# Attention and merge without a barrier between them, and three changes of order in a decoder layer on eight cores

## The edit

Attention's barrier is gone: each engine goes from its last attention unit to merge step 0 under waits of its own. TensorE and ScalarE take merge steps 0 and 1 inside the last turns of attention. Buffers that clashed change places (merge and embedding temporaries to 78 KB, two accumulators to 190 KB). VectorE does its first 8 merge steps ahead of its wait for layer-norm and router constants. GpSimd and SyncE start the loads of the next stage when the tiles that they overwrite are free. In the turns, `turn_half(j, 0)` comes earlier, and the embeddings of a turn are split in two pairs. The last group is routed in turn 18 ahead of that turn's embeddings, and ranked and placed between its two pairs. In the expert loop GpSimd's wait for evacuated rows, the scatter and `load_down` now stand ahead of `load_gate_up`.

```diff
-        etmp = [[R(190 + 4 * j + 2 * q, 2) for q in range(2)] for j in range(2)]
+        etmp = [[R(78 + 4 * j + 2 * q, 2) for q in range(2)] for j in range(2)]
+        M0 = 2
...
@@ TensorE
+            def merge_step(it):
+                if it == 0:
+                    pe.wait_ge(s_e[0], NU)
+                    pe.wait_ge(s_e[1], NU)
...
+                    if bi == 3 and it % 16 == 0:
+                        pe.wait_ge(s_ao, 15 + it // 16)
...
-            stage_end(pe, 2)
+                if it >= NU and it - NU < M0:
+                    merge_step(it - NU)
...
-            for it in range(8):
+            for it in range(M0, 8):
                 merge_step(it)
...
+                if i in (7, 11, 15):
+                    rank((i - 7) // 4)
+                if i == 18:
+                    rank(3)
...
@@ ScalarE
-            stage_end(act, 2)
...
+                if NU + 1 <= it and it - NU - 1 < M0:
+                    merge_step(it - NU - 1)
@@ VectorE
-            stage_end(dve, 2)
...
+            for it in range(8):
+                merge_step(it)
             dve.wait_ge(s_lnp, 32)
             dve.wait_ge(s_ecst, 16 * 4)
...
+                if i == 18:
+                    route(3)
+                for it in range(4 * (i - LP), 4 * (i - LP) + 2):
+                    if i >= LP:
+                        embed(it)
...
@@ GpSimd
-            stage_end(pool, 2)
+            pool.wait_ge(s_z[0], NU)
+            pool.wait_ge(s_z[1], NU)
             pool.dma_start(out=wau_bf.rearrange("p k n -> p (k n)"), in_=wau_d).then_inc(s_gw[3], 16)
+            pool.wait_ge(s_al, NU)
+            pool.wait_ge(s_ae, NU)
             pool.dma_start(out=gw[2].rearrange("p k n -> p (k n)"), in_=win_d[5]).then_inc(s_gw[4], 16)
...
+                if i == 18:
+                    place(3)
...
-                if 1 <= n <= NTL:
-                    nxt = n - 1 + (2 if n == 1 or tiles[n - 1][0] == "o" else 4)
-                    if n == 1:
-                        nxt = 3
-                    if nxt < NTL:
-                        pool.wait_ge(s_eu, 2 * n)
-                        load_gate_up(nxt)
                 if n >= 2:
                     m = n - 2
...
                     nxt = 3 if m == 0 else m + (2 if tiles[m][0] == "o" else 4)
                     if nxt < NTL:
                         load_down(nxt)
+                if 1 <= n <= NTL:
+                    nxt = n - 1 + (2 if n == 1 or tiles[n - 1][0] == "o" else 4)
+                    if n == 1:
+                        nxt = 3
+                    if nxt < NTL:
+                        pool.wait_ge(s_eu, 2 * n)
+                        load_gate_up(nxt)
...
@@ SyncE
-            sp.wait_ge(s_bar, 8)
+            sp.wait_ge(s_o, NU)
             sp.dma_start(out=g_bc, in_=ln1g_d.partition_broadcast(128)).then_inc(s_lnp, 16)
```

More of the change, by code:

```diff
@@ L261, in build @@
         hT = [R(204, 1.25, BF16).rearrange("p (k n) -> p k n", k=4), R(160.5, 1.25, BF16).rearrange("p (k n) -> p k n", k=4)]
-        tailT = [R(190 + 2 * j, 2, BF16).rearrange("p (k n) -> p k n", k=8) for j in range(2)]
+        tailT = [R(78 + 2 * j, 2, BF16).rearrange("p (k n) -> p k n", k=8) for j in range(2)]
         yo = [R(198, 4), R(22, 4), R(26, 4)]
@@ L383, in _ @@
             pe.wait_ge(s_cb, 16 * 2)
+            def merge_step(it):
+                tc, pr, cc = merge_steps[it]
+                c = pr * 4 + cc
+                if it == 0:
+                    pe.wait_ge(s_e[0], NU)
+                    pe.wait_ge(s_e[1], NU)
+                for bi in range(2):
+                    if it < 8 and cc == 0:
+                        pe.wait_ge(s_gw[(0, 1, 4, 5)[2 * pr + bi]], 16)
+                    if it >= 1:
+                        pe.wait_ge(s_sig, 2 * it + bi - 1)
+                    for k in range(8):
+                        t = pe.matmul(bank(bi), lhsT=gw[2 * pr + bi][:, k, cc * 128:(cc + 1) * 128], rhs=XT[tc][:, k, :], start=(k == 0), stop=(k == 7))
+                    t.then_inc(s_mpe, 1)
+                for bi, wsb, src in ((2, wpu_bf, PO), (3, wau_bf, AO)):
+                    if it == 0:
+                        pe.wait_ge(s_gw[bi], 16)
+                    if bi == 3 and it % 16 == 0:
+                        pe.wait_ge(s_ao, 15 + it // 16)
+                    if it >= 1:
+                        pe.wait_ge(s_mul, 2 * it + bi - 3)
+                    for k in range(4):
+                        t = pe.matmul(bank(bi), lhsT=wsb[:, k, c * 128:(c + 1) * 128], rhs=src[tc][:, k, :], start=(k == 0), stop=(k == 3))
+                    t.then_inc(s_mpe, 1)
             for it in range(-1, NU + 3):
@@ L454, in turn_half, with rank, embed @@
                 t.then_inc(s_t, 1)
-            for it in range(8):
+            for it in range(M0, 8):
                 merge_step(it)
+            def rank(b4):
+                pe.wait_ge(s_log, min(4 * b4 + 5, NT))
+                pe.wait_ge(s_m, b4 + 1)
+                if b4 >= 1:
+                    pe.wait_ge(s_mc, b4)
+                for u in range(4):
+                    o_ = bank(7)[:, 256 + 32 * u:288 + 32 * u]
+                    t = pe.matmul(o_, lhsT=mask01, rhs=Mb[:, u, :], start=True, stop=(u == 0 and b4 == 0))
+                    for w in range(u):
+                        t = pe.matmul(o_, lhsT=ones_bf, rhs=Mb[:, w, :], start=False, stop=(w == u - 1 and b4 == 0))
+                    if b4 >= 1:
+                        t = pe.matmul(o_, lhsT=ones_bf, rhs=Mc[:, 0:32], start=False, stop=True)
+                t.then_inc(s_rank, 1)
+            def embed(it):
+                q, hh = it // 2, it % 2
+                gb_, pb_ = 2 * (it % 2), 2 * (it % 2) + 1
+                if it == 0:
+                    pe.wait_ge(s_pgld, 16 * 3)
+                    pe.wait_ge(s_sig, 2 * NM)
+                    pe.wait_ge(s_mul, 2 * NM)
+                if hh == 0:
+                    pe.wait_ge(s_xt1, 2 * q + 2)
+                if it >= 2:
+                    pe.wait_ge(s_isg, it - 1)
+                    pe.wait_ge(s_imul, it - 1)
+                for k in range(8):
+                    t = pe.matmul(bank(gb_), lhsT=XR[q][:, k, :], rhs=wpg_bf[:, k, hh * 512:(hh + 1) * 512],
+                                  start=(k == 0), stop=(k == 7))
+                t.then_inc(s_ig, 1)
+                for k in range(2):
+                    t = pe.matmul(bank(pb_), lhsT=pT[:, k, q * 128:(q + 1) * 128], rhs=wpp_bf[:, k, hh * 512:(hh + 1) * 512],
+                                  start=(k == 0), stop=(k == 1))
+                t.then_inc(s_ip, 1)
             pe.wait_ge(s_wold, 16)
@@ L505, in _ @@
                     pe.matmul(bank(7)[:, 448:480], lhsT=ones_bf, rhs=Mc[:, 0:32], start=True, stop=True).then_inc(s_cnt, 1)
-                for it in range(4 * (i - LP), 4 * (i - LP) + 4):
+                for it in range(4 * (i - LP) + 2, 4 * (i - LP) + 4):
                     if i >= LP:
[L508 to L526, removed]
+                        embed(it)
             pe.wait_ge(s_idb, 1)
-            stage_end(pe, 3)
+            stage_end(pe, 2)
             def rows_down(m, gi):
@@ L624, in _, with merge_step @@
             stage_end(act, 1)
+            def merge_step(it):
+                if it == 0:
+                    act.wait_ge(s_z[0], NU)
+                    act.wait_ge(s_z[1], NU)
+                for bi in range(2):
+                    act.wait_ge(s_mpe, 4 * it + bi + 1)
+                    if it >= 2 and bi == 0:
+                        act.wait_ge(s_mg, it - 1)
+                    act.activation(out=etmp[it % 2][bi], in_=bank(bi), func=AF.Sigmoid).then_inc(s_sig, 1)
             for it in range(NU + 4):
@@ L668, in turn_half, with route, embed @@
                 act.copy(out=XR[j][:, 4 * hh:4 * hh + 4, :], in_=bank(6).rearrange("p (k n) -> p k n", k=4)).then_inc(s_xt1, 1)
-            for it in range(8):
+            for it in range(M0, 8):
                 merge_step(it)
+            def route(b4):
+                act.wait_ge(s_rt, RT_N * b4 + 2)
+                act.activation(out=v_gs, in_=v_gs, func=AF.Sigmoid).then_inc(s_rs, 1)
+                act.wait_ge(s_rt, RT_N * b4 + 20)
+                act.activation(out=v_w1, in_=v_w1, func=AF.Sigmoid).then_inc(s_rs, 1)
+            def embed(it):
+                act.wait_ge(s_ig, it + 1)
+                if it >= 2:
+                    act.wait_ge(s_imul, it - 1)
+                else:
+                    act.wait_ge(s_mg, NM)
+                act.activation(out=sgb[it % 2], in_=bank(2 * (it % 2)), func=AF.Sigmoid).then_inc(s_isg, 1)
             for i in range(NI):
@@ L685, in _ @@
                     act.activation(out=sqj, in_=ACC[i], func=AF.Square, bias=st[:, i, 1:2], accum_out=st[:, i, 2:3]).then_inc(s_sq, 1)
-                if 0 <= j < NT:
-                    turn_half(j, 0)
                 if 8 + 2 * i + 1 < NM:
                     merge_step(8 + 2 * i + 1)
+                for it in range(4 * (i - LP), 4 * (i - LP) + 2):
+                    if i >= LP:
```

(134 more changed lines are left out.)

180 lines of the change are left out of this document (51 added, 129 removed).

## What the kernel has to compute

```python
proj = x @ w_in[i]                      # pool | q | k | v | gate_pool | gate_attn
pool_out = pool_mixer(u_pool, w_pool[i], pool_scale[i])
attn_out = stick_breaking_attention(q, k, v)
merged = gates[:, :, 0] * (pool_out @ w_pu[i]) + gates[:, :, 1] * (attn_out @ w_au[i])
x = layer_norm(DEEPNORM_ALPHA * x + merged @ w_o[i], ln1_g[i], ln1_b[i])
moe_out = hierarchical_moe(x, ...)      # 1 of 4 groups, 2 of its 8 experts, SwiGLU experts of width 512
ple = jax.nn.sigmoid(x @ w_pg[i]) * (p[i] @ w_pp[i])
x = layer_norm(DEEPNORM_ALPHA * x + moe_out + ple, ln2_g[i], ln2_b[i])
```

## Baseline

| | before |
|---|---|
| time, median of 3 runs (lowest to highest) | 1761.23 us (1757.04 to 1772.11) |
| the profiled execution: its time, span of its slowest core | 1779.44 us, 1777.9 us |
| spans of the 8 cores | 1681.4 to 1777.9 us |
| PE, DVE, ACT, POOL busy | 71%, 44%, 38%, 34% of the span |
| chain that ended last | PE 37%, DMA 22%, issue 13%, DVE 12% |
| in that chain: DMA arena<-wd,arena / x1rows<-arena | 7% / 4% |
| PE's waits for down weights of overflow tiles in the expert stage | 54.5 us, 9 times |

### Its profile

The page is one execution under the profiler, slowest core; times in us unless marked ns, Lnnn a source line. Parts: engine busy times, 40 slices in busy tenths (PEclk is TensorE's granted clock), DMA queues, the critical chain, the costliest instruction groups (busy, mean ns, idle before and its releaser), DMA issues.

```text
span 1777.9 us, 27419 instructions; the slowest of 8 cores (1681.4 to 1777.9 us)
## 1 busy us (share of the span) xinstructions
PE 1256.8 (71%) x8725; PEld 710.5 (40%) x8725; DVE 782.7 (44%) x1221; ACT 674.5 (38%) x1079; POOL 607.4 (34%) x635
## 2 busy tenths in 40 slices
PE   5997766666664599879678655779788888888300
PEld 2442222222221245445344244556556656656200
DVE  0727888888882234445352421222222222322144
ACT  1356777777772134233332111222222222222133
POOL 4120000000000144343546532455454545544443
PEclk9999789898897799989788877889899989989755
DMA  9967999999945799957775179877788678777598
GB/s 144 146 78 85 114 109 107 117 108 119 107 62 90 141 149 126 128 79 113 143 104 116 44 154 257 186 187 232 206 206 193 227 197 214 208 215 174 119 245 226
DMA packets 73305, 265.51 MB, mean 149 GB/s; under 512 B 37002, under 2 KB 38794, under 8 KB 55824
## 3 DMA queue, kind: packets, MB, share of 16 engines
q0 software_dynamic: 46816, 169.94, 63.7%
q1 hardware_dynamic: 26352, 93.82, 15.9%
HBM read 553.68 MB, written 120.13 MB: 379 GB/s over the span
## 4 chain that ended last, share of the span: by engine, by line
PE 37%; DMA 22%; issue 13%; DVE 12%; ACT 6%; another core or an unknown queue 4%; POOL 3%; SPq 1%; DVEq 1%; ACTq 0%; POOLq 0%
PE ps L540 7%; DMA arena<-wd,arena 7%; PE ps L577 5%; PE ps L379 5%; DMA arena<-yrows 5%; PE ps L584 4%; DMA x1rows<-arena 4%; DVE arena L831 4%; PE ps L436 3%; PE ps L520 3%; DVE arena L834 3%; DVE arena L822 2%; DMA arena<-pay 2%; PE ps L444 2%
## 5 line engine op out<-in xcount | busy, mean ns | idle before, releaser
L540 PE MATMUL ps<-arena 128*128 128x512 bf16 (+1 forms) x760 | 205.3, 419 | 62.4 <-DMA arena<-wd,arena 54.5
L584 PE MATMUL ps<-arena 128*128 128x160 bf16 (+1 forms) x2016 | 156.7, 229 | 27.8 <-issue 19.2
L577 PE MATMUL ps<-arena 128*128 128x160 bf16 (+1 forms) x2016 | 158.2, 232 | 14.5 <-issue 9.8
L1062 DVE TENSOR_TENSOR arena<-ps,arena 128x320 bf16<-128x320 f32 (+1 forms) x126 | 57.7, 458 | 247.0 <-PE ps L584 124.5
L577 PEld LDWEIGHTS ps<-arena 128*128 128x128 bf16 x2016 | 138.4, 101 | 51.5 <-issue 38.6
L584 PEld LDWEIGHTS ps<-arena 128*128 128x128 bf16 x2016 | 135.4, 99 | 33.9 <-issue 32.8
L395 PE MATMUL ps<-arena 128*128 128x512 bf16 (+1 forms) x320 | 112.4, 412 | 40.4 <-ACT arena L637 25.0
L540 PEld LDWEIGHTS ps<-arena 128*128 128x128 bf16 (+1 forms) x760 | 73.9, 104 | 150.5 <-issue 93.5
L420 PE MATMUL ps<-arena 128*128 128x512 bf16 (+1 forms) x160 | 60.6, 404 | 100.5 <-ACT arena L656 100.3
L1114 POOL DMA_DIRECT2D wcp<-wg x22 | 11.6, 529 | 336.2 <-DMA wcp<-wd 293.4
L436 PE MATMUL ps<-arena 128*128 128x512 bf16 x512 | 124.5, 399 | 1.4 <-ACTq L343 1.4
(11 more groups left out here) (201 smaller groups left out, 2273.1 us busy)
## 6 DMA issues: line engine op xcount, KB each, us to landing
arena<-wcp SPq DMA_DIRECT2D x66, 1024.0 KB
wcp<-wg POOLq DMA_DIRECT2D x22, 1024.0 KB, 38.1
wcp<-wu POOLq DMA_DIRECT2D x22, 1024.0 KB, 47.4
wcp<-wd POOLq DMA_DIRECT2D x22, 1024.0 KB, 55.9
arena<-yrows POOLq DMA_DIRECT2D x32, 512.0 KB, 17.8
arena<-wg POOLq DMA_DIRECT2D x10, 1024.0 KB
arena<-wu POOLq DMA_DIRECT2D x10, 1024.0 KB
arena<-wd POOLq DMA_DIRECT2D x10, 1024.0 KB
```

The lines of the kernel that those rows point to most:

```text
L540: t = pe.matmul(bank(6 + hh)[0:r1 - r0, :], lhsT=hT[m % 2][:, k, r0:r1], rhs=wslot[slot(m)][2][:, k, hh * 512:(hh + 1) * 512], start=(k == ...
L577: t = pe.matmul(bank(2 + 2 * q)[:, d * BASE:d * BASE + nr], lhsT=wg_[:, k, (2 * q + d) * 128:(2 * q + d + 1) * 128], rhs=xgT[n % 2][:, k, ...
L584: t = pe.matmul(bank(3 + 2 * q)[:, d * BASE:d * BASE + nr], lhsT=wu_[:, k, (2 * q + d) * 128:(2 * q + d + 1) * 128], rhs=xgT[n % 2][:, k, ...
```

## A guess before measuring

Busy DMA engines were taken to bound the merge stretch, so only their idle time could be won. Gains of 16 (idle DMA), 2 (barrier), 4 (routing) and 5 us (experts) sum to 27, taking 1761 to 1734 us, range 1698 to 1764.

## On the chip

The kernel now needs 5.4% more time.

| | before | after |
|---|---|---|
| time, median (lowest to highest) of 4 runs each | 1766.67 us (1757.04 to 1821.85) | 1862.26 us (1843.04 to 1865.74) |
| ratio, 95% interval | | 1.0538 (1.0432 to 1.0644) |
| experts start, median of 8 cores (range) | 1027 us (1006 to 1050) | 995 us (989 to 999) |
| length of the expert stage, by core | 548 to 624 us | 679 to 747 us |

The change costs 5.4%, some 95 us. The stage marks are TensorE's first gate matmul and last down matmul. The experts start 32 us earlier and then take far longer.

What follows compares the result with a forecast made beforehand.

Steps and rivals of the forecast that it cites:

- the give-back in the expert stage: Expert loop: overflow gate weights queue behind the next down load too, which returns nearly all of the 54.5 us.
- the 54.5 us saved: Expert stage: TensorE's summed waits for overflow tiles' down weights, which the new order takes away.
- a gain of 5 us: Expert stage: what was booked for the new load order after nearly all of the saving is given back.
- the room: Expert loop, ahead of an overflow tile's gate weights: 3 MB in some 15 us instead of 2 MB in 10.
- strongest objection: Expert loop: overflow gate weights ten times 3 us beyond old waits, merge gains nothing, 1780 us; slower overall had 0.12.
- the 30 us by which TensorE could be ahead: Merge: TensorE some 30 us ahead at the first w_o product; not booked, as the DMA engines are busy.
- the idle DMA time: Attention's end and merge: an earlier start can win only the DMA engines' idle time, 16 us.
- plus 2: Attention to merge: 2 us gained by dropping the barrier.
- Routing the last group first: Embeddings: routing the last group before them lets TensorE go on with two of them, about 4 us.
- 22 booked: Up to the experts: 16 us of idle DMA time, 2 for the barrier, 4 for routing the last group earlier.
- The overflow order's own promise: Expert loop: the new order takes away the waits for overflow tiles' down weights, 54.5 us in sum.

## Looking back

### Why the prediction was wrong

The prediction was 1734 us (1698 to 1764), faster, with 0.12 for slower. Measured were 1862.26 us against 1766.67 us, ratio 1.0538 (1.0432 to 1.0644).

**The main cause** is the new order in the expert loop, which puts the gate and up loads of an overflow tile behind the scatter of rows and behind the down load of the next base tile, in GpSimd's one queue. On the four cores of each profile whose matmul groups run without gaps TensorE waits 176 to 192 us for gate and up weights, where before it waited 2.5 to 4.8 us for them and 56 to 73 us for down weights, and the expert stage grows from 548 to 561 us to 679 to 705 us. With this order put back, the rest of the change kept, the stage took 561 to 581 us on such cores and the kernel 1732.85 us in the one run that can be compared (before there: 1751.23 to 1776.53 us). With this order alone, on the kernel before, the ratio was 1.0693 (1.0504 to 1.0883).

**It is what stands ahead of the loads, not the wait for the evacuated rows.** With the same late wait but the gate loads ahead of scatter and down load the ratio to before was 0.9975 (0.9884 to 1.0067) and gate and up waits were 4 to 25 us on the cores without gaps. With the gate loads moved only ahead of the down load, and the scatters left in front, gate and up waits of 42 to 61 us remained on such cores. On core 1 the changed kernel has nine waits behind a casting down load, 139 us together (eight of them 15.4 to 18.1 us), and 18 others of 41 us together, mostly 1 to 4 us; with the gate loads ahead of the down load the long ones were gone, and those of passes without casting loads still summed to 41.7 us. So the casting down load was the larger part and the scatters, their issue time of some 2 us a pass included, the smaller. The Trainium skill says (DMA: Bandwidth & Descriptors, section SWDGE vs HWDGE vs iDMA) that software descriptor generation has a single queue; its section Two DMAs through the same engine are not ordered adds that within one queue of one DMA engine descriptors start in order. By that rule a small indirect load starts only behind whatever was issued ahead of it, and the trace agrees: issued at 1229.83 us behind 3 MB, the gate weights let TensorE go on only at 1248.95 us.

**The step that failed.** The prediction held that the give-back in the expert stage would be "nearly all" of the 54.5 us saved, and booked a gain of 5 us. The saving was read rightly: down waits fell to at most 1 us. The give-back was mis-sized: 176 to 192 us instead of about 50. Three terms were wrong. First, the room: it gave 3 MB "some 15 us". Two tiles do take 15.5 us on TensorE (1216.3 to 1231.8 us in the pass looked at), but the first of those loads now goes out at 1221.17 us, 4.9 us into them, since the wait for the evacuated rows, a scatter and a down load come first. The overflow tile needs its gate weights at 1231.8 us, when the matmul group started at 1230.51 us ends: 10.6 us of room. Second, the queue: down weights behind 2 MB had landed 13.84 us after issue, and at that pace 3 MB are some 21 us, 6 us more than the room that it gave. The gate weights were there at 1248.95 us, after 27.8 us, and this queue also carried scatters, which the estimate left out, and gathers. So the wait was 17.18 us. Third, the count: it took only the ten passes with casting loads. The scatters stand in front in all 31, and one core waited for gate weights 27 times.

**The other side was named, and priced too low.** The prediction's strongest objection was overflow gate weights that come too late, ten times by 3 us beyond the old waits, for 1780 us. This was the mechanism; behind a casting down load the waits are some 10 us longer than the old ones (at most 7.1 us on that core), not 3 us, and the waits of the other passes were not in it.

**The merge.** The prediction refused the 30 us by which TensorE could be ahead and booked the idle DMA time, 16 us, plus 2. The first w_o product comes 14 us earlier (medians over the cores, 633 to 619 us), and the DMA share there is now 0.95 and 1.01. As a gain at the start of the experts that step was about right; that it is a gain in time no run shows. The wait for constants moved to the first turn, 24.48 us long, and was not removed. Moving that wait alone, with the barrier kept, started the experts 13 to 17 us earlier but left the time at 1.0018 (0.9969 to 1.0068).

**Routing the last group first.** Booked at 4 us. The embeddings, from the first product to the last, took 138 to 140 us before and 124 to 128 us after, and the way from there to the experts grew by 3 us, so it was worth about 10 us up to the experts, more than booked. In all, the experts start 32 us earlier (19 to 25 us where both forms of the early part ran on one chip), against 22 booked. With the old expert order the one run that can be compared is 18 to 44 us below those of before on that chip; that is too few runs to say what the early part is worth at the end.

**The overflow order's own promise** was tried too: with the new order kept only where a base tile's gate weights follow, the ratio was 0.9895 (0.9717 to 1.0073). Down waits of 9 to 56 us remained and gate and up waits of 27 to 94 us appeared. In each of the orders tried some weight was late: on the cores without gaps gate, up and down waits sum to 59 to 77 us before, 69 to 90 us with the gate loads ahead of scatter and down load but behind the wait for the evacuated rows, and 60 to 110 us with this one. No run moved the casting loads or the overflow loads out of this queue, so that they are its limit is argued, not shown.

### What to carry to other kernels

In a queue that serves in order, price a swap for both sides: list what now stands ahead of each transfer, when its reader needs it after the swap (not before, when an old wait still gave it time), and how often the pass comes. A transfer that may move little, such as an indirect load of a tile that is mostly unused, should not stand behind a large one with a later deadline. A stage that starts earlier is no gain until the end shows it.

### What else the runs showed

**Most overflow loads move nothing and still wait.** The software queue moved 163.65 MB on core 6. Copies of 22 experts (69 MB), casts of ten (31 MB) and 31 full overflow sets (98 MB) alone would be 198 MB, at 3 MB and three tensors an expert. Taking the sizes that the profile lists, copies and casts, the 32 reads of the experts' output rows (17 MB) and the projection and other plain loads (some 21 MB) already make 138 MB. That leaves some 25 MB for all gathers, scatters and overflow weights together, so most of the indirect weight loads moved nothing, yet TensorE waited for them up to 30 times a core.

**The granted clock fell with the added waits.** In the expert stage the granted clock fell from 0.92 to 0.94 (cores 4 to 7 before) to 0.85 to 0.87 (cores 0 to 3 after), so between the two levels 1.2 and 2.4 GHz it spent more time at the lower one, and PE busy rose by some 12 us for the same matmuls. Single groups show it: the 16 matmuls right behind the wait of 17.18 us took 1.86 us, the same 16 behind a wait of 1.01 us (1217.33 us) 1.05 us.

**Gaps inside matmul groups on one die.** In all eight profiles one die's TensorE shows idle time in the expert stage with no wait behind it: 28 to 61 us per core on cores 0 to 3 before, 70 to 100 us on cores 4 to 7 after, and at most 2 us on the other die of these two. PE busy is higher there too: 491 to 508 us before (473 to 483 us on the other die) and 534 to 543 us after (486 to 495 us). It looks like this (core 6 after, timeline; matmuls of one group of 16):

```profile
1344.61 0.99 PE L601 MATMUL ps<-arena 128*128 128x160 bf16 x12
1345.88 0.23 PE L601 MATMUL ps<-arena 128*128 128x160 bf16 x1 [0.28 <-issue]
...
1347.57 0.23 PE L601 MATMUL ps<-arena 128*128 128x160 bf16 x1 [1.46 <-issue]
...
1348.40 0.24 PE L601 MATMUL ps<-arena 128*128 128x160 bf16 x1 [0.60 <-issue]
```

It comes with the old order too (42 to 102 us on cores 4 to 7 of the changed kernel with the old expert order), so it isn't the change's doing, but it makes these the slowest cores. What it is stays open; no run here tells.
